# The row of the first gate by way of memory in place of identity products, in a two-block transformer kernel

## What was changed

The row of the first gate goes the way of the second. GpSimd waits for `gate_col`, stores it to row 0 of a buffer in memory, waits for the store and for `ho_sum` 1 (after which the place of `row_1` is free), and loads it on all partitions. `spread_row`, `keep_row` and their counters go; at chunk 11 of `w_or` TensorE waits for `h_out` 3 in place of the copies. The second gate uses row 1 of the buffer.

```diff
+            pool.wait_ge(gate_ready, 1)
+            pool.dma_start(gate_row[0, :].rearrange("(k p) -> p k", p=P), gate_col[:, :],
+                           allow_slow_non_contiguous=True).then_inc(gate_stored, 16)
+            pool.wait_ge(gate_stored, 16)
+            pool.wait_ge(ho_sum, 1)
+            pool.dma_start(row_1[:, :], gate_row[0:1, :].to_broadcast([P, D])).then_inc(row_1_landed, 16)
             tile, c0 = t_2.shift
             pool.wait_ge(mods_done, 10)
...
             pool.wait_ge(gate_ready, 2)
-            pool.dma_start(gate_row[0, :].rearrange("(k p) -> p k", p=P), gate_col[:, :],
+            pool.dma_start(gate_row[1, :].rearrange("(k p) -> p k", p=P), gate_col[:, :],
                            allow_slow_non_contiguous=True).then_inc(gate_stored, 16)
-            pool.wait_ge(gate_stored, 16)
-            pool.dma_start(row_2[:, :], gate_row[0:1, :].to_broadcast([P, D])).then_inc(row_2_landed, 16)
+            pool.wait_ge(gate_stored, 32)
+            pool.dma_start(row_2[:, :], gate_row[1:2, :].to_broadcast([P, D])).then_inc(row_2_landed, 16)
...
-            def spread_row(o):
-
-                for k in range(DT):
-                    mm = pe.matmul(ps[:, 4 + k // 4, (k % 4) * P:(k % 4 + 1) * P],
-                                   o.gain[:, k:k + 1].to_broadcast([P, P]), ident, start=True, stop=True)
-                mm.then_inc(o.row_mm.sem, 1)
...
-                if ph.name == "w_or" and j == 3:
-                    pe.wait_ge(gate_ready, 1)
-                    pe.wait_ge(h_out, 2)
-                    spread_row(o_1)
                 if ph.name == "w_or" and j == 11:
-                    pe.wait_ge(*o_1.row_moved(4))
+                    pe.wait_ge(h_out, 3)
...
-            def keep_row(o):
-
-                for i in range(4):
-                    act.wait_ge(*o.row_mm(1))
-                    act.copy(o.row[:, i * NW:(i + 1) * NW], ps[:, 4 + i, :]).then_inc(o.row_moved.sem, 1)
...
                 if ph.name == "w_or":
-                    if j == 6:
-                        keep_row(o_1)
                     if j == 12:
                         load_root()
```

More of the change, by code:

```diff
@@ L476, in build @@
         rows_summed, rows_kept = sem("rows_summed"), sem("rows_kept")
-        gate_stored, row_2_landed = sem("gate_stored"), sem("row_2_landed")
-        gate_row = nc.dram_tensor("gate_row", (1, D), F32, kind="Internal").ap()
+        gate_stored, row_1_landed, row_2_landed = sem("gate_stored"), sem("row_1_landed"), sem("row_2_landed")
+        gate_row = nc.dram_tensor("gate_row", (2, D), F32, kind="Internal").ap()
         opening_mm, opening_mods = sem("opening_mm"), sem("opening_mods")
@@ L630, in build, with __init__ @@
         class Tokens:
-            def __init__(self, y, row, gain=None, partial=False, row_landed=None, stream=True, expand=False):
-                self.y, self.row, self.gain, self.partial, self.stream = y, row, gain, partial, stream
+            def __init__(self, y, row, row_landed, partial=False, stream=True, expand=False):
+                self.y, self.row, self.partial, self.stream = y, row, partial, stream
                 self.expand = expand
-                self.row_mm = count("row_mm", 1 if row_landed is None else 0)
-                self.row_moved = count("row_moved", 4 if row_landed is None else 0)
-                self.row_ready = self.row_moved(4) if row_landed is None else (row_landed, 16)
+                self.row_ready = row_landed, 16
                 self.first_half = count("first_half", 1)
@@ L663, in build @@
         att1 = Attention(v1_tok, prob1, prob1_t, att_out, MLA_SCALE, lag=3, paired=True)
-        o_1 = Tokens(y_1, row_1, gate_col, True, expand=True)
+        o_1 = Tokens(y_1, row_1, row_1_landed, partial=True, expand=True)
         t_2 = Turn(xh_1, gains, (mods, 3 * DT))
-        o_2 = Tokens(y_2, row_2, partial=True, row_landed=row_2_landed)
+        o_2 = Tokens(y_2, row_2, row_2_landed, partial=True)
         t_3 = Turn(x_tok, column("mix_pre_g_2", 0, DT), halves=1, of=o_2)
@@ L670, in build @@
         s_merged = Split(gate2, DT, acts)
-        o_3 = Tokens(y_3, row_3, row_landed=row_3_landed)
+        o_3 = Tokens(y_3, row_3, row_3_landed)
         t_4 = Turn(x_tok, column("ffn_pre_g_2", 0, DT), halves=1, of=o_3)
-        o_4 = Tokens(y_4, row_4, row_landed=row_4_landed, stream=False)
+        o_4 = Tokens(y_4, row_4, row_4_landed, stream=False)
         last_of = {"w_or": o_1, "down_1": o_2, "out_2": o_3, "down_2": o_4}
```

## What the kernel has to compute

```python
mod = (cond @ w_mod[layer] + b_mod[layer]).astype(x.dtype)
shift_a, scale_a, gate_a, shift_m, scale_m, gate_m = [
    m[:, None, :] for m in jnp.split(mod, N_MOD, axis=-1)]
h = _rmsnorm(x, pre_mix_g[layer]) * (1.0 + scale_a) + shift_a
proj = h @ w_in[layer]
...
mix = jnp.concatenate([attn_out, rec_out], axis=-1) @ w_out[layer]
x = x + gate_a * _rmsnorm(mix, post_mix_g[layer])
h = _rmsnorm(x, pre_mlp_g[layer]) * (1.0 + scale_m) + shift_m
y = jnp.square(jax.nn.relu(h @ w_up[layer])) @ w_down[layer]
x = x + gate_m * _rmsnorm(y, post_mlp_g[layer])
```

## Where the time went without the edit

| what | value |
|---|---|
| three executions | 2630.62, 2631.47, 2631.82 us |
| span of the profiled execution (its own time is not listed) | 2628.2 us |
| busy: TensorE, VectorE, ScalarE, GpSimd | 2564.4, 1857.3, 1200.9, 55.8 us |
| `spread_row` (L957): matrix passes, busy time, 505 to 560 us | 32, 3.7 us |
| `keep_row` (L1516): four copies, from 512.03 us | 2.06 us |
| `gate_col` of the first gate written (L2315) | 328.0 us |
| sum of squares that ends with `ho_sum` 1 (L1311): last matrix pass starts | 469.5 us |
| `w_raw` from `in_down`, whole span: median from issue to landing | 4.3 us |
| ScalarE's casts waiting for `w_raw` from `in_qfb`, 325 to 360 us | 14.8 us, 8 times |
| VectorE busy of each 10 us, 380 to 420 us | 9.96, 9.93, 9.93, 9.93 us |

### Profiler output for the unedited kernel

How to read it: one execution, slowest core, us unless ns; L and a number is a source line. 1 busy time by engine, 2 the same in 40 slices (tenths; PEclk the granted TensorE clock), 3 DMA queues, 4 the chain that set the end, 5 groups by cost and what they waited for, 6 DMA issues and landing times.

```text
span 2628.2 us, 39796 instructions
## 1 busy us (share of the span) xinstructions
PE 2564.4 (98%) x15037; PEld 2160.5 (82%) x15037; DVE 1857.3 (71%) x2312; ACT 1200.9 (46%) x1538; POOL 55.8 (2%) x83
## 2 busy tenths in 40 slices
PE   6999999989999999999999999999999999999998
PEld 4678877778888888888888888888888888888887
DVE  6778899888864466645659999896666666665444
ACT  4354644564434344444544444475544444444443
POOL 2100000020000000000010000000000000000000
PEclk9999999999999999999999999999999999999999
DMA  9988875858866666666565655566466656666664
GB/s 381 365 297 303 280 289 182 310 196 288 283 214 199 194 186 187 193 194 192 174 202 176 206 163 169 169 200 202 157 201 186 187 187 185 190 192 208 193 193 158
DMA packets 156187, 567.09 MB, mean 216 GB/s; under 512 B 17965, under 2 KB 18386, under 8 KB 155168
## 3 DMA queue, kind: packets, MB, share of 16 engines
q1 hardware_dynamic: 150912, 548.47, 63.7%
q0 software_dynamic: 4832, 16.68, 1.8%
q10 hardware_dynamic: 320, 0.25, 0.0%
HBM read 563.22 MB, written 2.11 MB: 215 GB/s over the span
## 4 chain that ended last, share of the span: by engine, by line
PE 75%; DVE 3%; issue 1%; ACT 1%; POOL 0%; DVEq 0%; ACTq 0%; POOLq 0%
PE ps L889 31%; PE ps L886 15%; PE ps L908 9%; PE ps L909 9%; PE ps L910 9%; DVE w_lo L1905 1%; DVE pr L1996 0%; PE ps L991 0%; PE ps L1017 0%; PE ps L945 0%; DVE tmp L2028 0%; DVE pr L2036 0%; PE ps L1009 0%; POOL ring L834 0%; ACT w_hi L1393 0%
## 5 line engine op out<-in xcount | busy, mean ns | idle before, releaser
L1905 DVE TENSOR_TENSOR w_lo<-w_raw,w_hi 128x1024 fp32r<-128x1024 f32 x868 | 1049.7, 1217 | 627.6 <-ACT w_hi L1390 348.0
L889 PE MATMUL ps<-acts,w_hi 128*128 128x512 f32 x4096 | 1322.8, 398 | 16.5 <-DVE w_lo L1905 7.4
L886 PEld LDWEIGHTS ps<-acts,w_lo 128*128 128x128 f32 x4096 | 770.7, 188 | 167.1 <-issue 0.5
L1393 ACT CAST w_hi<-w_raw 128x1024 fp32r<-128x1024 f32 (+1 forms) x538 | 560.5, 1047 | 618.3 <-PE ps L889 513.7
L886 PE MATMUL ps<-acts,w_lo 128*128 128x256 f32 x4096 | 829.3, 279 | 1.2 <-issue 1.2
L889 PEld LDWEIGHTS ps<-acts,w_hi 128*128 128x128 f32 x4096 | 642.2, 189 | 42.1 <-issue 18.3
L1390 ACT CAST w_hi<-w_raw 128x1024 fp32r<-128x1024 f32 x330 | 341.4, 1040 | 468.3 <-PE ps L910 388.2
L908 PE MATMUL ps<-w_hi,ff 128*128 128x512 f32 x864 | 336.4, 389 | 0.0
L910 PE MATMUL ps<-w_hi,ff 128*128 128x512 f32 x864 | 336.1, 389 | 0.0
L909 PE MATMUL ps<-w_lo,ff 128*128 128x512 f32 x864 | 336.1, 389 | 0.0
L908 PEld LDWEIGHTS ps<-w_hi,ff 128*128 128x128 f32 x864 | 162.2, 188 | 34.6 <-issue 0.8
(11 more groups left out here) (336 smaller groups left out, 1537.9 us busy)
## 6 DMA issues: line engine op xcount, KB each, us to landing
w_raw<-in_down SPq DMA_DIRECT2D x216, 512.0 KB, 4.3
w_raw<-in_gate_up SPq DMA_DIRECT2D x176, 512.0 KB, 4.2
mod_w<-in_w_mod SPq DMA_DIRECT2D x128, 512.0 KB, 6.0
w_raw<-in_up SPq DMA_DIRECT2D x128, 512.0 KB, 4.4
w_raw<-in_in_cg SPq DMA_DIRECT2D x96, 512.0 KB, 4.2
w_raw<-in_out SPq DMA_DIRECT2D x64, 512.0 KB, 4.4
w_raw<-in_in_qfb SPq DMA_DIRECT2D x48, 512.0 KB, 5.7
mod_w<-in_w_mod_first SPq DMA_DIRECT2D x32, 512.0 KB, 8.8
```

Source lines behind the costliest of these rows:

```text
L886: mm = pe.matmul(ps[:, bank, 0:T], w_lo[:, slot, k, c:c + P], lin_.act[:, kk, 0, :], start=False, stop=at_last and n == 0, skip_group_chec ...
L889: mm = pe.matmul(ps[:, bank, :], w_hi[:, slot, k, c:c + P], lin_.act[:, kk, :, :], start=at_first, stop=at_last and n == 1, skip_group_che ...
L1393: act.copy(w_hi[:, slot, 0:kn, 0:lin_.width], w_raw[:, slot, 0:kn, 0:lin_.width]).then_inc(hi_ready, 1)
L1905: dve.tensor_tensor(low[cut], raw[cut], high[cut].bitcast(F32), ALU.subtract).then_inc(lo_ready, 1)
```

## Measured

About level: a run takes 0.47% more time than it did.

The changed kernel took 2644.51 us against 2632.05 us before (medians of nine executions each). The ratio is 1.0047 with a 95% interval of 1.0038 to 1.0057, so the change costs about 12.4 us (10 to 15 us). It is slower by clearly more than 0.2%; the prediction of 2638.5 us had the direction, and its range of 2630 to 2645 us holds the median by 0.5 us; four of the nine executions lie above it.

A forecast was written before the change was run, and what follows sets the result against it. Around the first gate VectorE and the memory stream together, not TensorE, were taken to bound the kernel. Store +6, broadcast +2 and removal -1 gave +7 us: 2638.5 us forecast, range 2630 to 2645 us.

The forecast's parts named there:

- all three terms of the sum: Forecast loss: +6 us for the store at 328 us, +2 for the broadcast, -1 for the removed products and copies.
- The products and copies lie off the path; their removal gains about 1 us: In `w_or`, 3.7 us of TensorE and 2.06 of ScalarE go; only VectorE's 1.10 us wait at 515 us can shrink.
- The store slows other traffic for some 9 us, of which 5 to 7 us reach VectorE: At 328 us, 2048 single elements slow weight loads with no blocks in stock; counted as +6 us.
- VectorE cannot win it back: After the store at 328 us VectorE stays nearly full until 420 us, so the 5 to 7 us remain lost.
- The broadcast of 1 MB costs about 2 us: At about 470 us, in a saturated stretch, it costs 2.5 us, of which about 2 us reach the path.
- The strongest way to the other side: Store and broadcast cost 1 us or less, copies give 1 to 2: about 2630.5 us; within 0.2% had chance 0.36.
- The picture of a missing stock of blocks: TensorE had blocks in stock at the second gate's store; at 328 us there are none, so 5 to 7 us reach VectorE.
- the first term: The single-element store at 328 us: +6 us, from 5 to 7 of 9 us of slowed traffic reaching VectorE.

## Afterwards

### Why the prediction was right in its direction and short by 6 us

The main cause of the 12.4 us is the store of the gate's column as 2048 single elements. Added alone to the kernel before it costs 8.7 us (2639.21 against 2630.50 us); with the same 8 KB at the same place written as 128 runs of 64 bytes the changed kernel takes 2635.97 us, 5.5 us more than before in place of 12.4, and VectorE's wait of 6.8 us behind the store is gone. The two parts, 8.7 and 5.5 us, do not add up to 12.4 exactly; each is known to some 2.5 us either way. That the predicted range holds the time, by 0.5 us, is in part luck: all three terms of the sum came out on the slow side.

- **The products and copies lie off the path; their removal gains about 1 us.** Right that they lie off the path, wrong on the gain: with the products and copies removed and nothing put in their place the kernel took 2631.64 us, no measurable difference (ratio 0.9998, 0.9987 to 1.0008). VectorE's wait of 1.10 us that the saved copies were to shorten is 1.13 us in the changed kernel: the copies did hold up that cast before, but now its block lands late. A gain of 1.2 us appears one block earlier instead, ahead of where the copies ran; a delay beside a 16 KB packet of the instruction queue, which falls one block later in the changed kernel, fits both, and no run isolates it. And a term was left out: the 3.7 us of products had kept TensorE busy. Without them its pause grew from 1.18 to 3.87 us, the granted clock went to half, and VectorE had to wait 1.16 us for TensorE at the end of the phase: 1.7 us lost in that phase. With the store alone added and the products kept, VectorE loses nothing there.
- **The store slows other traffic for some 9 us, of which 5 to 7 us reach VectorE.** The mechanism was right; it was read from the second gate's store, beside which TensorE had blocks in stock and lost nothing. The term was mis-sized: 7.7 us came through in the changed kernel and 8.7 us with the store alone, not 6. The side pieces of `w_mod` were held up as well as the weight blocks, and VectorE ran out of both; its longest wait, 6.80 us, is for a side piece. The Trainium skill has the shape of the store as a rule, in "DMA: Bandwidth & Descriptors", section "Rules for kernel authors": a strided last dimension becomes one descriptor per element, and one should make it contiguous instead. The traces do not count descriptors, but the times agree with the advice: the same 8 KB landed in 13.9 us as single elements and in 4.7 us as runs of 64 bytes.
- **VectorE cannot win it back.** Right: measured against the same instructions of the kernel before, it is 9.1 us behind at 351 us and regains 0.4 us of that, at 441 us, until the broadcast sets it back to 12.5 us at 492 us.
- **The broadcast of 1 MB costs about 2 us.** Right in kind, mis-sized: VectorE loses 3.8 us there in the trace of the changed kernel (3.4 us net of the 0.4 us regained ahead of it), because the cast that it waits for gets its weight block late. The wait is 3.85 to 3.94 us in all three profiled kernels with the broadcast and at most 0.33 us in the three without it. With the store as runs of 64 bytes and the broadcast as it is the kernel took 5.5 us more than before. No run has the broadcast by itself.
- **The strongest way to the other side**, blocks and pieces in flight that cover most of the store, did not come about: weights issued around the store landed after 12.3 us, side pieces after 12.6 us, in place of 6.4 and 6.6 us, and VectorE ran out of both.

The sum of the prediction was +6 +2 -1 = +7 us; the trace shows +7.7 +3.4 -1.2 +1.7 = +11.6 us, and the timed difference is 12.4 us. The picture of a missing stock of blocks, on which the first term rested, is only half of it: with the single-element store held back to 395 us, where weight blocks are used slowly, the kernel still took 2641.90 us. VectorE waited for no block there, but TensorE stopped for 3.03 and 3.78 us for no reason that the profile names, the clock fell, and 3.7 us were lost at these stops.

### What to carry to other kernels

Cost a DMA by how many pieces it is cut into and by what shares its engines at that moment, not by its bytes: here 8 KB in 2048 pieces took 7.7 us from the path, while 1 MB in long rows took some 3.4 us. A transfer that is free in one phase says little on another: look at what each engine has in stock where it will land, instructions included. And before taking work off an engine that waits anyway, check whether that work keeps its clock up: without the 3.7 us of products TensorE's clock fell to half.

### What the runs showed of the hardware that was not expected

- A store of 2048 single elements to memory brought the traffic of the other queues down from above 400 GB/s to some tens of GB/s for about 9 us, though the DMA engines stayed busy for much of that time; with 128 runs of 64 bytes it only dipped, to 231 GB/s at the lowest. The Trainium skill says in "DMA: Bandwidth & Descriptors", section "Queues, rings and completion order", that each DMA engine takes turns between the queues it has work for, packet by packet; the trace shows that such turns left the weights a small part of their traffic, and not why.
- During such a store in a phase of many small matrix passes, TensorE stopped for 3.03 and 3.78 us with nothing to wait for in the profile; the 16 KB packets of the instruction queue, 3.5 to 5.3 us apart in the kernel before, had a gap of 10.2 us. Stops of the same kind of up to 2.58 us stand in traces without a store at that place.
- TensorE's clock fell to half behind pauses of 3.87 us (changed kernel) and 4.04 us (removal alone) in `w_or`, and behind one of 3.84 us in `w_oa` (changed kernel); behind the pause of 1.18 us of the kernel before it stayed at full speed.
